# Moving the expert up-projection of a PEER layer into the routing loop, and its weight multiply into the down-projection

**Profile.** One profiled execution on the slowest core, in us unless ns is written; L12 is line 12 of the kernel. 1 busy time (PEld: TensorE's weight loads), 2 busy tenths in 40 slices (PEclk: granted clock), 3 DMA queues, 4 the chain that ended last, 5 costly groups with the idle time before them and its releaser, 6 DMA issues.

```text
span 19342.3 us, 255122 instructions; the slowest of 8 cores (19108.7 to 19342.3 us)
## 1 busy us (share of the span) xinstructions
PE 12164.7 (63%) x62442; PEld 5212.7 (27%) x62442; DVE 7432.5 (38%) x18831; ACT 6058.1 (31%) x14158; POOL 509.2 (3%) x708
## 2 busy tenths in 40 slices
PE   0000197444488888888345555555558888889994
PEld 0000043222222222222122222222223333434442
DVE  0111111333345555554001788888871111113334
ACT  1111210444433333333002666666661111110001
POOL 0000011000000000000110000000000000000000
PEclk9999698666666666666677555555558988999996
DMA  7888375122100000000334000000003333345553
GB/s 177 214 204 195 95 68 73 68 72 73 64 5 3 3 3 3 3 3 10 77 70 78 6 10 10 10 11 15 13 12 78 73 75 75 73 85 94 94 98 94
DMA packets 1191615, 1201.89 MB, mean 62 GB/s; under 512 B 521618, under 2 KB 1086994, under 8 KB 1161234
## 3 DMA queue, kind: packets, MB, share of 16 engines
q1 hardware_dynamic: 687380, 796.50, 15.0%
q0 software_dynamic: 502784, 389.07, 14.2%
HBM read 1465.44 MB, written 109.05 MB: 81 GB/s over the span
## 4 chain that ended last, share of the span: by engine, by line
PE 51%; DVE 13%; ACT 10%; DMA 9%; issue 8%; SPq 5%; another core or an unknown queue 2%; DVEq 1%; ACTq 1%; POOLq 0%; POOL 0%
PE ps L411 29%; PE ps L870 7%; SPq L122 5%; DMA wo<-w_o 4%; PE ps L693 4%; PE ps L682 4%; PE ps L680 3%; DMA wad<-w_ada 3%; ACT Pex L864 3%; ACT hxt L397 2%; DVE hxt L401 1%; ACT uT L908 1%; DVE p L839 1%; DVE cand L825 1%
## 5 line engine op out<-in xcount | busy, mean ns | idle before, releaser
L870 PE MATMUL ps<-ident_b,Tmk 128*128 128x128 bf16 x8192 | 2142.7, 265 | 1640.7 <-ACT Pex L864 958.3
L864 ACT ACTIVATE Pex<-s_sb,B 128x128 f32<-128x128 f32 x8192 | 2420.3, 388 | 86.4 <-DVE Tmk L866 56.5
L866 DVE SCALAR_TENSOR_TENSOR Tmk<-s_sb,R,Pex 128x128 bf16<-128x128 f32 x8192 | 2291.4, 347 | 271.0 <-ACT Pex L864 254.0
L411 PE MATMUL ps<-h2T,uT 128*128 128x512 bf16 x8192 | 2032.8, 415 | 471.3 <-ACT uT L908 471.3
L698 DVE TENSOR_TENSOR accs<-accs,Pt 128x512 f32<-128x512 f32 x2080 | 1439.3, 692 | 1168.5 <-ACT Pt L692 1133.4
L411 PE MATMUL ps<-vt,wgl 128*128 128x512 bf16 x8192 | 1769.7, 379 | 26.4 <-DMA vt<-peer_v 26.4
L692 ACT ACTIVATE Pt<-ps 128x512 bf16<-128x512 f32 x2112 | 1261.1, 597 | 1447.7 <-DVE accs L698 948.0
L870 PEld LDWEIGHTS ps<-ident_b,Tmk 128*128 128x128 bf16 x8192 | 851.5, 104 | 2932.3 <-issue 2918.7
L347 PE MATMUL ps<-scb,wab 128*128 128x2 bf16 x6144 | 177.3, 165 | 1882.6 <-ACT wab L341 1882.6
L411 PEld LDWEIGHTS ps<-h2T,uT 128*128 128x128 bf16 x8192 | 850.4, 105 | 1612.9 <-issue 817.4
L693 PE MATMUL ps<-Pt,vh 128*128 128x512 bf16 x2112 | 1071.9, 508 | 97.6 <-DVE attT L706 48.8
(11 more groups left out here) (199 smaller groups left out, 10412.0 us busy)
## 6 DMA issues: line engine op xcount, KB each, us to landing
wad<-w_ada SPq DMA_DIRECT2D x96, 4096.0 KB, 50.2
nB_x<-x_full SPq DMA_DIRECT2D x64, 2048.0 KB, 8.4
ub<-peer_u POOLq DMA_DIRECT2D x128, 1024.0 KB, 8.4
vt<-peer_v POOLq DMA_DIRECT2D x128, 1024.0 KB, 7.9
wc<-w_in POOLq DMA_DIRECT2D x48, 1024.0 KB, 12.5
wo<-w_o POOLq DMA_DIRECT2D x256, 128.0 KB, 3.1
WdT<-WTs SPq DMA_DIRECT2D x64, 512.0 KB, 6.6
wtl<-WdT SPq DMA_DIRECT2D x128, 256.0 KB, 2.8
```

Source lines behind the costliest of these rows:

```text
L411: S.op("pe", lambda e: e.matmul(pt_ap, lhsT=l, rhs=r, start=(i == 0), stop=(i == n - 1)), reads=reads, writes=[pb])
L864: S.op("act", lambda e: e.activation(out=pe_[:], in_=s_sb[:, 2 * h + 1, :], func=AF.Exp, bias=B1[:, h, i1:i1 + 1]), reads=[b_s, b_B1], wri ...
L866: S.op("dve", lambda e: e.scalar_tensor_tensor(out=tm_[:], in0=s_sb[:, 2 * h + 1, :], scalar=R1[:, h, i1:i1 + 1], in1=pe_[:], op0=ALU.is_g ...
L870: S.op("pe", lambda e: e.matmul(pt[:, ii * 128:(ii + 1) * 128], lhsT=tm_[:], rhs=ident_b[:], start=(h == 0), stop=(h == PH - 1)), reads=[t ...
```

**Starting point.**

- time before, median of 2 runs (lowest to highest): 19508.81 us (19453.83 to 19563.79)
- profiled execution: its time / span of its slowest core: 19343.66 us / 19342.3 us
- busy over the span: PE / DVE / ACT: 63% / 38% / 31%
- up-projection in the trace: about 14550 to 17390 us, 128 chunks
- down-projection in the trace: about 17400 to 19200 us

**Reference program.**

```python
def peer(h, w_q, keys, u, v):
    q = (h @ w_q).reshape(B, S, PEER_HEADS, 2, PEER_DK // 2)
    s = jnp.einsum('bshpd,hpkd->bshpk', q, keys)
    ...                                   # top 16 of each half, top 16 of their 256 sums
    g = jax.nn.softmax(top.astype(jnp.float32), axis=-1).astype(h.dtype)
    ...
        act = jnp.einsum('td,tkd->tk', h_b, u[e_b])
        wgt = g_b * jax.nn.gelu(act, approximate=False)
        return jnp.einsum('tk,tkd->td', wgt, v[e_b])
```

**Modification.** The stage of the up-projection becomes a generator that is advanced once ahead of each of the 256 routing groups: by turns it loads and transposes a chunk of `u`, all four copies on ScalarE, or does that chunk's 64 matmuls and two GELUs, which now write `wgo` as they are. The multiply by the routing weights moves into the down-projection: each group of 1,024 experts loads both `WgT` and `WdT`, and one VectorE instruction multiplies them, issued one group ahead. The buffers of `v` go from 3 to 2. The key and query buffers are released before routing, behind one more barrier.

```diff
+                def p2a_gen():
+                    for ec in range(NE // 128):
...
+                        cast_load(ut[:].rearrange("p (a n) -> p a n", n=LW), utb,
+                                  peer_u[ec * 128:(ec + 1) * 128, :].rearrange("p (a n) -> p a n", n=LW))
+                        for g0 in range(0, DC, 8):
...
+                                S.op("pe", lambda e: e.transpose(out=pv[:, (dc - g0) * 128:(dc - g0 + 1) * 128],
+                                                                 in_=ut[:, dc * 128:(dc + 1) * 128], identity=ident_b[:]),
+                                     reads=[utb, b_idb], writes=[pb])
+                            S.op("act", lambda e: e.copy(out=uTt[:, g0:g1, :], in_=r3(pv[:, 0:(g1 - g0) * 128])),
+                                 reads=[pb], writes=[uTb])
+                        yield
+                        for tg in range(NQG):
+                            pt, pb = psum()
+                            mm_acc(pt[:, 0:QG], pb, [(uTt[:, dc, :], h2T[:, dc, tg * QG:(tg + 1) * QG]) for dc in range(DC)], [uTb, b_h2T])
+                            S.op("act", lambda e: e.activation(out=wg[:, tg * QG:(tg + 1) * QG], in_=pt[:, 0:QG], func=AF.Gelu),
+                                 reads=[pb], writes=[wgb])
+                        S.dma("sp", WgT[ec * 128:(ec + 1) * 128, :], wg[:], reads=[wgb])
+                        yield
...
                     for g in range(32):
+                        for _ in range(per_step):
+                            next(p2a, None)
                         pt, pb = psum()
...
-                    S.dma("sp", wl[:], WdT[ec * 128:(ec + 1) * 128, :], writes=[wlb])
...
-                        S.op("dve", lambda e: e.tensor_tensor(out=wg[:, tg * QG:(tg + 1) * QG], in0=gt[:],
-                                                              in1=wl[:, tg * QG:(tg + 1) * QG], op=ALU.mult),
-                             reads=[gtb, wlb], writes=[wgb])
...
-                vt = [sb(st, f"vt{i}", [128, G, DW], BF16) for i in range(3)]
+                wtl2, b_wtl2 = sb(st, "wtl2", [128, G, TL], BF16)
+                vt = [sb(st, f"vt{i}", [128, G, DW], BF16) for i in range(2)]
...
+                def load_wg(eg):
                     wl, wlb = wgl[eg % 2]
                     S.dma("sp", wl[:], WgT[eg * 128 * G:(eg + 1) * 128 * G, :].rearrange("(c p) t -> p c t", p=128), writes=[wlb])
+                    S.dma("sp", wtl2[:], WdT[eg * 128 * G:(eg + 1) * 128 * G, :].rearrange("(c p) t -> p c t", p=128), writes=[b_wtl2])
+                    S.op("dve", lambda e: e.tensor_tensor(out=wl[:], in0=wl[:], in1=wtl2[:], op=ALU.mult),
+                         reads=[wlb, b_wtl2], writes=[wlb])
+
+                load_wg(0)
+                for eg in range(NEG_):
+                    wl, wlb = wgl[eg % 2]
+                    if eg + 1 < NEG_:
+                        load_wg(eg + 1)
                     for dt in range(NDW):
```

More of the change, by code:

```diff
@@ L762, in build @@
             with ExitStack() as st:
-                kf, b_kf = sb(st, "kf", [128, HP, 128], F32)
-                kb_, b_kb = sb(st, "kb", [128, HP, 128], BF16)
                 kT, b_kT = sb(st, "kT", [128, HP, 128], BF16)
[L766 to L775, removed]
@@ L776, in build @@
-                qT, b_qT = sb(st, "qT", [128, HP, TL], BF16)
[L777 to L781, removed]
-                        pt, pb = psum()
-                        mm_acc(pt[:, 0:QG], pb, [(wt[:, dc, :], h2T[:, dc, tg * QG:(tg + 1) * QG]) for dc in range(DC)], [wb, b_h2T])
-                        S.op("act", lambda e: e.copy(out=qT[:, hp, tg * QG:(tg + 1) * QG], in_=pt[:, 0:QG]), reads=[pb], writes=[b_qT])
+                qT, b_qT = sb(st, "qT", [128, HP, TL], BF16)
@@ new lines, in build @@
+                with ExitStack() as st2:
+                    kf, b_kf = sb(st2, "kf", [128, HP, 128], F32)
+                    kb_, b_kb = sb(st2, "kb", [128, HP, 128], BF16)
+                    S.dma("sp", kf[:], peer_keys.rearrange("h p k d -> k (h p) d"), writes=[b_kf])
+                    S.op("dve", lambda e: e.tensor_copy(out=kb_[:], in_=kf[:]), reads=[b_kf], writes=[b_kb])
+                    for g0 in range(0, HP, 8):
+                        pt, pb = psum()
+                        pv = pbf(pt)
+                        for hp in range(g0, min(HP, g0 + 8)):
+                            S.op("pe", lambda e: e.transpose(out=pv[:, (hp - g0) * 128:(hp - g0 + 1) * 128], in_=kb_[:, hp, :],
+                                                             identity=ident_b[:]), reads=[b_kb, b_idb], writes=[pb])
+                        n8 = min(HP, g0 + 8) - g0
+                        S.op("act", lambda e: e.copy(out=kT[:, g0:g0 + n8, :], in_=r3(pv[:, 0:n8 * 128])), reads=[pb], writes=[b_kT])
+                    wq = [sb(st2, f"wq{i}", [128, DC, 128], BF16) for i in range(2)]
+                    for hp in range(HP):
+                        wt, wb = wq[hp % 2]
+                        cast_load(wt[:], wb, peer_wq[:, hp * 128:(hp + 1) * 128].rearrange("(dc p) n -> p dc n", p=128))
+                        for tg in range(NQG):
+                            pt, pb = psum()
+                            mm_acc(pt[:, 0:QG], pb, [(wt[:, dc, :], h2T[:, dc, tg * QG:(tg + 1) * QG]) for dc in range(DC)], [wb, b_h2T])
+                            S.op("act", lambda e: e.copy(out=qT[:, hp, tg * QG:(tg + 1) * QG], in_=pt[:, 0:QG]), reads=[pb], writes=[b_qT])
+                    S.barrier()
@@ new lines, in build @@
+                ub = [sb(st, f"ub{i}", [128, D], BF16) for i in range(2)]
+                uT = [sb(st, f"uT{i}", [128, DC, 128], BF16) for i in range(2)]
+                wgo = [sb(st, f"wgo{i}", [128, TL], BF16) for i in range(2)]
+                LW = min(2048, D)
+                def p2a_gen():
+                    for ec in range(NE // 128):
+                        k = ec % 2
+                        ut, utb = ub[k]; uTt, uTb = uT[k]; wg, wgb = wgo[k]
+                        cast_load(ut[:].rearrange("p (a n) -> p a n", n=LW), utb,
+                                  peer_u[ec * 128:(ec + 1) * 128, :].rearrange("p (a n) -> p a n", n=LW))
+                        for g0 in range(0, DC, 8):
+                            g1 = min(DC, g0 + 8)
+                            pt, pb = psum()
+                            pv = pbf(pt)
+                            for dc in range(g0, g1):
+                                S.op("pe", lambda e: e.transpose(out=pv[:, (dc - g0) * 128:(dc - g0 + 1) * 128],
[4 more added lines that the diff above has]
+                        yield
+                        for tg in range(NQG):
+                            pt, pb = psum()
+                            mm_acc(pt[:, 0:QG], pb, [(uTt[:, dc, :], h2T[:, dc, tg * QG:(tg + 1) * QG]) for dc in range(DC)], [uTb, b_h2T])
[3 more added lines that the diff above has]
+                        yield
@@ L785, in build @@
+                p2a = p2a_gen()
+                n_yield = 2 * (NE // 128)
+                n_steps = NTL * 32
+                per_step = -(-n_yield // n_steps)
                 s_sb, b_s = sb(st, "s_sb", [128, HP, 128], F32)
@@ L879, in build @@
                         S.dma("sp", WdT_v[:, g8 * 16:(g8 + 1) * 16, ts_], wts[:, g8 * 16:(g8 + 1) * 16, :], reads=[wtb])
[L880 to L894, removed]
-                    S.dma("sp", wl[:], WdT[ec * 128:(ec + 1) * 128, :], writes=[wlb])
[L896 to L914, removed]
-                        S.op("dve", lambda e: e.tensor_tensor(out=wg[:, tg * QG:(tg + 1) * QG], in0=gt[:],
-                                                              in1=wl[:, tg * QG:(tg + 1) * QG], op=ALU.mult),
-                             reads=[gtb, wlb], writes=[wgb])
-                    S.dma("sp", WgT[ec * 128:(ec + 1) * 128, :], wg[:], reads=[wgb])
@@ L919, in build @@
+                for _ in p2a:
+                    pass
                 S.barrier()
@@ L927, in build @@
                 wgl = [sb(st, f"wgl{i}", [128, G, TL], BF16) for i in range(2)]
-                vt = [sb(st, f"vt{i}", [128, G, DW], BF16) for i in range(3)]
+                wtl2, b_wtl2 = sb(st, "wtl2", [128, G, TL], BF16)
+                vt = [sb(st, f"vt{i}", [128, G, DW], BF16) for i in range(2)]
                 iv = 0
-                for eg in range(NE // (128 * G)):
+                NEG_ = NE // (128 * G)
+                def load_wg(eg):
                     wl, wlb = wgl[eg % 2]
                     S.dma("sp", wl[:], WgT[eg * 128 * G:(eg + 1) * 128 * G, :].rearrange("(c p) t -> p c t", p=128), writes=[wlb])
+                    S.dma("sp", wtl2[:], WdT[eg * 128 * G:(eg + 1) * 128 * G, :].rearrange("(c p) t -> p c t", p=128), writes=[b_wtl2])
[6 more added lines that the diff above has]
+                        load_wg(eg + 1)
                     for dt in range(NDW):
-                        v_, vb_ = vt[iv % 3]; iv += 1
+                        v_, vb_ = vt[iv % 2]; iv += 1
```

**Estimate beforehand.** Routing was taken as bound by ScalarE's and VectorE's exponentials and masks, the up- and down-projection by TensorE. 19510 + 490 (merged loop) + 200 (down-projection) = 20200 us, range 19850 to 20950.

**After the run.** Run time went up by 2.2%.

The changed kernel took 19796.72 us (median of 11 runs, 19724.02 to 19979.96), the kernel before 19460.67 us beside it (median of 10 runs, 19243.31 to 19882.64). The ratio is 1.0222, 95% interval 1.0172 to 1.0272: by that ratio about 430 us slower, and whether by more than 2% stays open, as the interval holds 1.02. The ratio compares only executions in which no die was slowed by a lowered clock, which is why it is larger than that of the two medians, 336 us apart.

A forecast was written before the change was run, and what follows sets the result against it.

The forecast's parts named there:

- The order of each engine's instructions keeps the stages in series: Merged routing and up-projection: queue order forbids most overlap; ScalarE waits for its GELU, VectorE for ScalarE during 64 matmuls.
- 26 us a chunk, 490 us lost in the loop: Merged loop: ScalarE loses 26 us a chunk, 3330 us over 128, against 2840 for the stage that goes: 490 lost.
- About 13 us in each of 16 groups, 200 us, in the down-projection: Down-projection: multiply and loads hold VectorE 25 to 30 us, PSUM banks hide about 14; some 13 us, 16 times.
- The other side: Merged loop: TensorE's bursts run beside the exponentials, only 670 us of 2840 remain, about 17550 us; faster by over 2%: 0.05.

**Why the prediction was right, and where its sizes were off.**

**The cause.** The kernel became slower because the interleaving overlaps next to nothing, and because the deferred multiply stops TensorE. ScalarE waits 1746 us in the merged loop of routing and up-projection for the up-projection's products, while VectorE waits for ScalarE; the loop took 6789 us where the two stages one after the other took 6588. The down-projection went from 1771 to 2039 us, 236 us of it TensorE waiting for PSUM banks that VectorE couldn't empty. 201 + 268 = 469 us on one core, against about 430 by the ratio of the runs. Runs with the same work in another order show it both ways: with the up-projection's matmuls spread behind the routing matmuls the loop took 5118 us, and with the multiply moved behind part of the accumulations, the weights loaded in halves and the third buffer of `v` back the down-projection took 1771 us again.

**"The order of each engine's instructions keeps the stages in series."** Right. Between two groups of exponentials ScalarE stands 8.8 and 5.0 us for the two products of a chunk. Both queues matter, as the prediction said: with the GELUs issued one group later the loop fell by 430 us, a quarter of the 1671 that spreading gave, since the next group's own matmuls still stood behind the burst of 64.

**"26 us a chunk, 490 us lost in the loop."** The forecast took 26 us lost by ScalarE's exponentials for each chunk of 128 experts (6.9 in the transpose step, though the terms given add up to 6.7; 18.5 for the burst of 64 matmuls and 0.6 for a GELU), 3330 us in 128 chunks, less 2840 us for the stage that goes. The mechanism was right, the size too large: 201 us, of which 26 are a longer wait for the first loads of the down-projection. The time without exponentials was nearly as counted, 6.3 us in the transpose step and 19.2 in the matmul step, 25.5 together: the burst took 16.2 to 16.4 and not 18.5, and the change of ScalarE's table, which the sum left out, added about 1.4 us (found by putting a copy in the place of GELU; of the two loads of 1.28 us in a chunk, one hides inside a wait for TensorE).

The step that was mis-sized is another: all of the 25.5 us was counted as new, but the kernel before already spent 21.0 us on a pair of groups whose exponentials take 18.9. Those 2.1 us, 270 in 128 chunks, were there before; what was added is 23.4 us a chunk. Besides, the first transpose step of each of the eight tiles of 128 tokens costs nothing, as it runs beside the top-16 part on VectorE (148 us from one tile's last group to the next tile's first, in both kernels). So the groups grew by 2938 us and not by 3330. The stage that went took 2759 us and not 2840 (2761 on core 5, from 14510 to 17271 us, where the table of the kernel before says about 14550 to 17390). 2938 - 2759 = 179; the other 22 of the 201 us come mostly from the loop's end, where those first loads are waited for.

**"About 13 us in each of 16 groups, 200 us, in the down-projection."** The forecast let the multiply and its loads stop VectorE for 25 to 30 us, of which the PSUM banks hide 14. Right in mechanism and nearly in size: TensorE waited 15.7 to 18.1 us in 14 groups, 236 us in all, and lost 32 us more in matmuls at the lower clock behind each halt, which the sum had not. In the group traced VectorE waited 23.5 us for the loads, and the banks covered 12.9; the multiply itself took 4.4 us, not up to 11. What the sum didn't see either: with the multiply moved alone, behind half of the accumulations, TensorE waited 79 us for `v`, which VectorE's halt had covered, and the stage took 1881 us and not 1771. Whether the two buffers of `v` or the size of the loads made that wait isn't separated.

**The other side.** 17550 us was named as the time if TensorE's work ran beside the exponentials, with 670 us of ScalarE's added work on top of routing. The change as made is far from it. The spread order goes most of the way: its loop took 5118 us, where 3829 us of routing and these 670 would be 4499, and the whole 18268 us, while the down-projection still carried its loss.

**The time.** 20200 us was forecast, with 19850 to 20950 as the range, and slower by over 2% as the likeliest case. The median is 19797, 53 us under the range's lower end; by the ratio, on the 19508.81 from which the prediction started, it is 19942, inside. The direction and both mechanisms held; that the kernel is slower by more than 2% isn't settled, with an interval of 1.0172 to 1.0272. The sum of 690 us was 469 on the core traced, and it came that near with errors of both signs in its terms.

**What to carry to other kernels.**

Interleaving two stages in the program's text overlaps them only as far as each engine's queue lets it: a burst put whole between two groups makes every engine wait for the next one in turn, and the sum stays a sum. Before merging, follow one step through all queues and ask of each instruction that waits what ready work stands behind it; spread the long work in small pieces, here one or two matmuls behind each matmul of the short work. The same holds for a helper moved into another stage: issue its loads early, and put the instruction that uses them where they have landed.

**What the runs showed of the hardware.**

In the changed kernel a bf16 multiply of 128x8192 took 4.42 us on VectorE, 0.54 ns an element of a partition; in the kernel before, a multiply of 128x512 with an f32 input took 0.69 us, 1.35 ns an element. Estimating the one from the other was 2.5 times too much.

A change of ScalarE's function table is a row of its own, 1283 ns, right ahead of the instruction that needs it, and it didn't start while that instruction waited: in the merged loop the load ahead of the first GELU began 8.77 us into ScalarE's wait, when the first product was done, and was over before the second.

TensorE's granted clock, as a mean, was 0.50 in routing before, the lower of its two levels (1.2 of 2.4 GHz), and 0.90 in the up-projection, 0.67 over both. In the merged loop it was 0.68, with 16.4 us for the burst of 64 matmuls shown; in the spread order it was 0.79, though TensorE's work then came in pieces of one to two matmuls. In the down-projection it was 1.00 ahead of a halt of 15.7 us, 0.58 over the first 7 us behind it, and 1.00 again from there.
